# Filler matmuls around the normalized tiles, ScalarE one tile ahead, and the residual stored unscaled

## The edit

TensorE gets filler matmuls, whose results nobody reads, into bank 5: fourteen of 512 columns once the router weights are scaled, and one of 256 columns after the transposes of each chunk. ScalarE normalizes tile t + 1 before it copies out the chunks of tile t. The pass that scaled X1 by ALPHA is gone: X1 is stored as it is, from the time its statistics are done, and the unit matrix that TensorE uses at the end is replaced by one that holds ALPHA on its diagonal, which VectorE writes after the expert loop.

```diff
--- before.py
+++ after.py
@@ -261,6 +261,7 @@
         lnf_b = at(128, 2, D)
         diag0 = at(144, TS, P)
         sq = at(148, D)
+        alpha_ident = at(146.5, P)
         zsum_f, zneg, zvar, zroot = (at(146 + i / 16, TS, 1) for i in range(4))
 
 
@@ -384,7 +385,6 @@
         g5_out = sem("g5_out")
         g5_ready = sem("g5_ready")
         diag_ready = sem("diag_ready")
-        x1_scaled = sem("x1_scaled")
         z_begun = sem("z_begun")
         z_summed = sem("z_summed")
         z_spread = sem("z_spread")
@@ -513,7 +513,7 @@
                 sp.dma_start(row_dram.rearrange("(t p q) d -> t p (q d)", t=TS, q=4)[t], XH[:, t, :]).then_inc(rows_out, 16)
 
             for t in range(TS):
-                sp.wait_ge(x1_scaled, t + 1)
+                sp.wait_ge(x_rstd_need, t + 1)
                 sp.dma_start(x1_dram[t * P:(t + 1) * P, :], X1[:, t, :]).then_inc(x1_out, 16)
 
             sp.wait_ge(x_rstd_need, TS)
@@ -819,6 +819,11 @@
                                           tile_position=(0, q * B))
             mm.then_inc(g5_out, 1)
 
+            def keep_busy(count, width):
+
+                for _ in range(count):
+                    nc.tensor.matmul(bank[5][:, 0:width], ones, wr.rearrange("p k n -> p (k n)")[:, 0:width], start=True, stop=True)
+
             def logits(n):
                 t, q = divmod(n, 4)
                 pe.wait_ge(h_evac, n + 1)
@@ -828,6 +833,7 @@
                 return mm
 
             pe.wait_ge(wr_scaled, 1)
+            keep_busy(14, S)
             for n in range(4 * TS):
                 t, q = divmod(n, 4)
                 if n >= 4:
@@ -837,6 +843,7 @@
                 for i in range(4):
                     mm = nc.tensor.transpose(bank[(0, 1, 6, 7)[n % 4]][:, i * P:(i + 1) * P], XH[:, t, (4 * q + i) * P:(4 * q + i + 1) * P], ident)
                 mm.then_inc(h_out, 1)
+                keep_busy(1, 256)
                 if n >= 2:
                     logits(n - 2)
             logits(4 * TS - 2)
@@ -937,12 +944,12 @@
             pe.wait_ge(diag_ready, 1)
             pe.wait_ge(ye_ready, n_it * 3 + 2)
             pe.sem_inc(step, 1)
-            weighed(0, ident, X1b[:, 0, :], True)
-            weighed(1, ident, X1b[:, 1, :], True)
+            weighed(0, alpha_ident, X1b[:, 0, :], True)
+            weighed(1, alpha_ident, X1b[:, 1, :], True)
             for t in range(TS):
                 if t >= 2:
                     pe.wait_ge(z_summed, t - 1)
-                    weighed(t, ident, X1b[:, t, :], True)
+                    weighed(t, alpha_ident, X1b[:, t, :], True)
                 pe.wait_ge(token_rows_in[t], 16 + 64)
                 weighed(t, diag0[:, t, :], Y[:, t, 0, :], False).then_inc(z_begun, 1)
 
@@ -1148,11 +1155,15 @@
             nc.scalar.copy(lgb, bank[3][:, 0:NG + NE]).then_inc(shift_copied, 1)
             act.wait_ge(g5_out, 1)
             nc.scalar.copy(g5b, bank[4][:, :]).then_inc(g5_ready, 1)
-            for t in range(TS):
+            def normed(t):
+
                 act.wait_ge(x_rstd_ready, t + 1)
                 nc.scalar.activation(XH[:, t, :], X1[:, t, :], ACT.Identity, bias=nmean[:, t, :], scale=rstd2[:, t, :]).then_inc(xh_ready, 1)
-                act.wait_ge(xh_ready, t + 1)
-                nc.scalar.activation(X1[:, t, :], X1[:, t, :], ACT.Copy, scale=ALPHA).then_inc(x1_scaled, 1)
+
+            normed(0)
+            for t in range(TS):
+                if t + 1 < TS:
+                    normed(t + 1)
                 for q in range(4):
                     n = 4 * t + q
                     act.wait_ge(h_out, n + 1)
@@ -1581,8 +1592,8 @@
                     expert_rows(i * 3 + r, ye)
                     gated(i * 3 + r)
             for t in range(TS):
-                o = v.tensor_scalar_mul(diag0[:, t, :], ident, wtok[:, t, 0:1])
-            o.then_inc(diag_ready, 1)
+                v.tensor_scalar_mul(diag0[:, t, :], ident, wtok[:, t, 0:1])
+            v.tensor_scalar_mul(alpha_ident, ident, ALPHA).then_inc(diag_ready, 1)
             expert_rows(n_it * 3, gu)
 
             def summed(t):
```

## The program it belongs to

```python
xl = _ln_affine(ALPHA * xl + mod_l[2][:, None, :] * mix_l, ln_a_g[i], ln_a_b[i])
hl = _modulate(_layernorm(xl), mod_l[3], mod_l[4])
# _hier_moe(h): the router, then the experts
p_g = jax.nn.softmax((h @ w_rg).astype(jnp.float32) + b_rg, axis=-1)
wg, gidx = lax.top_k(p_g, 1)
logit_e = ((h @ w_re).astype(jnp.float32) + b_re).reshape(N, N_GROUPS, EXPERTS_PER_GROUP)
logit_in = logit_e[jnp.arange(N), gidx[:, 0]]
we, eidx = lax.top_k(jax.nn.softmax(logit_in, axis=-1), TOP_K)
...
y_l = _hier_moe(hl.reshape(-1, D), *moe).reshape(hl.shape)
xl = _ln_affine(ALPHA * xl + mod_l[5][:, None, :] * y_l, ln_f_g[i], ln_f_b[i])
```

## Where the time went without the edit

| | |
|---|---|
| median of 3 runs | 2013.08 us (2011.56 to 2014.21) |
| profiled execution | 2012.27 us, its span 2010.4 us |
| granted TensorE clock, mean | 0.912 |
| busy share of the span | TensorE 85%, VectorE 42%, ScalarE 21%, GpSimd 14% |
| chain that ended last, largest lines | weight-load issue (L490) 11%, TensorE L887 10%, TensorE L908 5% |
| mean DMA rate | 253 GB/s |

### Profiler output for the unedited kernel

The page is one execution under the profiler, slowest core; times in us unless marked ns, Lnnn a source line. Parts: engine busy times, 40 slices in busy tenths (PEclk is TensorE's granted clock), DMA queues, the critical chain, the costliest instruction groups (busy, mean ns, idle before and its releaser), DMA issues. The chain is left out here.

```text
span 2010.4 us, 26591 instructions
## 1 busy us (share of the span) xinstructions
PE 1710.8 (85%) x10002; PEld 997.6 (50%) x10003; DVE 837.6 (42%) x1210; ACT 427.9 (21%) x756; POOL 273.5 (14%) x320
## 2 busy tenths in 40 slices
PE   3779999999998989989996748939877939998895
PEld 0258888888876445557885722313222303332232
DVE  5077767622995069973325331202111202222225
ACT  0261123322343156652121300000000000000001
POOL 0000012310052000000002121202111202221120
PEclk8889999999998979999997558969988969999997
DMA  9957778832224220005203549989999998999956
GB/s 403 416 215 311 306 311 343 324 132 84 105 84 174 94 88 1 1 8 211 95 22 147 229 176 400 396 321 397 396 400 396 398 372 327 396 386 399 398 205 251
DMA packets 149133, 508.52 MB, mean 253 GB/s; under 512 B 11920, under 2 KB 11936, under 8 KB 114896
## 3 DMA queue, kind: packets, MB, share of 16 engines
q1 hardware_dynamic: 134096, 448.34, 57.5%
q10 hardware_dynamic: 5088, 35.71, 4.7%
q0 software_dynamic: 9888, 23.64, 3.2%
HBM read 485.07 MB, written 31.74 MB: 257 GB/s over the span
## 5 line engine op out<-in xcount | busy, mean ns | idle before, releaser
L887 PE MATMUL banks<-arena 128*32 128x512 f32 x3072 | 377.7, 641 | 129.7 <-DMA arena<-in_w_up 127.8
L887 PEld LDWEIGHTS banks<-arena 128*32 128x32 f32 x3072 | 99.0, 115 | 363.9 <-issue 361.0
L639 PE MATMUL banks<-lat_high,in_high 128*128 128x512 f32 x576 | 230.1, 399 | 20.2 <-DVE in_low L1211 10.3
L640 PE MATMUL banks<-lat_low,in_high 128*128 128x512 f32 x576 | 227.1, 394 | 0.0
L644 PE MATMUL banks<-lat_high,in_low 128*128 128x512 f32 x576 | 226.9, 394 | 0.0
L1557 DVE COPY arena<-banks 128x512 f32<-128x512 f32 x48 | 33.3, 693 | 451.3 <-PE banks L887 451.3
L908 PE MATMUL banks<-arena 128*32 128x512 f32 x1568 | 179.3, 597 | 2.2 <-DMA arena<-in_w_down 1.1
L1211 DVE TENSOR_TENSOR in_low<-arena,in_high 128x2048 fp32r<-128x2048 f32 x36 | 83.4, 2316 | 176.8 <-ACT in_high L985 176.7
L1239 DVE SCALAR_TENSOR_TENSOR arena<-arena 128x2048 f32<-128x2048 f32 x60 | 141.8, 2364 | 5.4 <-DMA arena<-in_w_mod 3.4
L639 PEld LDWEIGHTS banks<-lat_high,in_high 128*128 128x128 f32 x576 | 109.5, 190 | 41.6 <-DVE in_low L1211 11.8
L644 PEld LDWEIGHTS banks<-lat_high,in_low 128*128 128x128 f32 x576 | 109.1, 189 | 24.0
(11 more groups left out here) (296 smaller groups left out, 2220.3 us busy)
## 6 DMA issues: line engine op xcount, KB each, us to landing
arena<-in_w_mod SPq DMA_DIRECT2D x96, 1024.0 KB, 8.1
arena<-in_w_down SPq DMA_DIRECT2D x88, 1024.0 KB, 14.0
arena<-in_w_gate SPq DMA_DIRECT2D x88, 1024.0 KB
arena<-in_w_up SPq DMA_DIRECT2D x88, 1024.0 KB
arena<-in_w_in ACTq DMA_DIRECT2D x34, 1024.0 KB, 4.8
arena<-in_w_out SPq DMA_DIRECT2D x16, 1024.0 KB, 5.3
arena<-expert_rows SPq DMA_DIRECT2D x16, 512.0 KB, 10.5
arena<-in_x SPq DMA_DIRECT2D x4, 1024.0 KB, 10.2
```

The costliest lines, as they stand in the source:

```text
L639: nc.tensor.matmul(bank[u][:, :], hi, xh, start=first, stop=False)
L640: nc.tensor.matmul(bank[u][:, :], hi, xl, start=False, stop=False)
L887: mm = nc.tensor.matmul(bank[2][i * B:(i + 1) * B, :], xgT[:, k, :], WGU[s][:, c, n, kk * DE:(kk + 1) * DE], start=(k < 2), stop=(k >= KD ...
```

## A guess before measuring

TensorE at a low clock was taken to bound the router stage. After the stall, two chunks by 1116.2, twelve at 1.65 us and two router groups at 0.46 end near 1136, saving 8 to 9 us: 2004 us, range 1999 to 2020.

## On the chip

Run time went up by 0.68%.

| | before | with the change |
|---|---|---|
| median of 14 runs | 2012.9 us | 2025.3 us |
| range | 2008.1 to 2021.8 us | 2022.5 to 2032.8 us |
| ratio, 95% interval | | 1.0068 (1.0057 to 1.0079) |
| profiled execution, its span | 2012.27, 2010.4 us | 2027.58, 2025.7 us |

The kernel became slower by 0.7%, some 12 to 14 us. The change moved lines: the router matmul L826 of before is now L831, the transposes L838 are L844, the normalization L1153 is L1161, the copy-out L1159 is L1170, and L825 are the fillers. A chunk is four transposes, in the changed kernel a filler, and the router matmuls of an earlier chunk, which show as eight instructions of 36 columns.

The account below looks back on a forecast made before the run.

Parts of the forecast that it names:

- The stage is set by TensorE at 1.2 GHz, and its length reaches the end: Router stage: TensorE at clock 0.50 takes about 2.5 us a chunk, sums end at 1144.4, and savings should reach the end.
- Fourteen fillers bridge the wait for the first tile at full clock: Ahead of tile 0: fillers from 1084.9 lift the clock some 6 us after beginning and end near 1100, tile 0 normalized at 1100.4.
- ScalarE's new order stalls TensorE about 5.5 us and the clock drops: At tile 0's first evacuation, ending 1108.6 behind tile 1's normalization: TensorE, out of work near 1103, stalls and its clock drops.
- The clock returns near 1116, and twelve chunks pass at 1.65 us: After the stall: two chunks pass by 1116.2, then twelve more run at 2.4 GHz, 1.65 us each with filler.
- fourteen chunks in all and two router groups of 0.46 us: Rest of the stage after the stall: two chunks, twelve more and two router groups, ending near 1136.
- The rival: Router stage: one small filler does not lift the clock after the stall; sixteen chunks at 3.3 us, 2023 us; slower 0.24.
- The dropped ALPHA pass, the earlier store and the ALPHA matrix lie off the path: Scaling pass, residual store and alpha matrix: claimed to lie off the path that sets the time; no size given.

## Afterwards

### Why the prediction was wrong

The prediction was 2004 us, 1999 to 2020, with 0.60 on faster; the kernel took 2025.3 us, 0.7% more than the 2012.9 us before. The loss arose in one stage, from the end of tile 0's normalization to the end of the last router matmul: 44.0 us before, 56.5 us with the change.

The main cause: each chunk (four transposes, a 256-column filler, eight router matmul instructions of 36 columns) ran with TensorE's clock at 1.2 GHz, where the filler only adds time. A chunk took 3.31 us instead of 2.45, and thirteen chunks make 13 x 0.86 = 11.2 of the stage's 12.5 us. With the chunk fillers taken out the changed kernel took 2016.1 us, 1.0012 of before (0.9991 to 1.0033). The clock was low because ScalarE, told to normalize tile 1 ahead of tile 0's first copy-out, left TensorE idle for 3.58 us just ahead of the first router matmul: the clock fell from 2.4 to 1.2 GHz in that time, and the mix that followed did not bring it back. That it is the idle time and not the mix alone is shown twice. With four more 512-column fillers in that gap and nothing else changed, the clock stayed at 1.00, a chunk took 1.72 us and the kernel 2004.8 us, 0.9954 of before (0.994 to 0.9969). With the gap removed by normalizing tile t + 1 behind the second copy-out of tile t, and no filler added, it took 1999.2 us, 0.9931 (0.9905 to 0.9956).

The rest of the 12.5 us: from the first transpose to the first router matmul it took 8.1 us instead of 2.6, by the stall and the first three fillers, 5.5 us more; and three waits for tiles 1 to 3, which had lengthened the chunks before by 1.4 us each, are gone, 4.2 us less.

Point by point:

- *The stage is set by TensorE at 1.2 GHz, and its length reaches the end.* Right. In both traces the span ends 866.0 us after the last router matmul, and the stage's 12.5 us are close to the 12.4 us between the medians. That time was 866.1 to 869.1 us in the other six kernels traced, so a single trace bears it out to some 3 us.
- *Fourteen fillers bridge the wait for the first tile at full clock.* In part. They took 13.55 us and ended 2.1 us ahead of the tile with the clock at 1.00, but it fell at about 1104, behind that wait, and was back only near 1107.3. So tile 0's first chunks ran mostly at 1.2 GHz, against the prediction, and the fillers ahead brought little: with ScalarE's old order the first router matmul started 4.34 us after the first transpose, and in the kernel before with the chunk fillers alone, without the fourteen, 4.70 us after (one trace of each). The changed kernel without the chunk fillers, but with the fourteen, shows no cost of theirs that its interval could tell from zero.
- *ScalarE's new order stalls TensorE about 5.5 us and the clock drops.* Right in kind. The stall was 3.58 us, because the clock had already fallen and the first three chunks' transposes and fillers took 4.5 us and not some 2.6; without the chunk fillers it was 5.71 us.
- *The clock returns near 1116, and twelve chunks pass at 1.65 us.* Wrong, and this is the step that failed. The only recovery that the prediction had read was one at the start of the expert loop, where TensorE runs 512-column matmuls one behind the other, from 1191.3 us on in the chain of work and at the high clock from about 1197:

```profile
1191.32 9.86 PE banks L887 x64
```

```profile
1196.00:1198.00 2.00, 2.00 (x17) 0.51 (x13) 0.00 (x0) 0.00 (x0) 0.00 (x0) 0.76 1.03 381
```

The chunks are another load: thirteen of them ran for 43 us at 0.50 and did not lift the clock. The same kernel with a 512-column filler in each chunk came back to 1.00 some 13.6 us after the stall in its traced execution and took 2009.5 us at the median, 0.998 of before (0.9961 to 1.0). Where the clock was up, a chunk took 1.71 us, so the 1.65 was well sized.

- *What is left behind the recovery: fourteen chunks in all and two router groups of 0.46 us.* Both miscounted, and the errors cancel. Thirteen chunks and three groups are left when the first router matmul starts, and three groups took 2.76 us at 2.4 GHz, 0.92 each; at the high clock that is some 24 us either way.
- *The rival: the small filler doesn't lift the clock, chunks at 3.3 us, 2023 us.* This is what happened, with its chunk time to 0.01 us. Its sum leaves the stall out (sixteen chunks from the first tile on, a stage of some 54 us where 56.5 was measured), and 2025.3 lies above its 2023. It had a chance of 0.24, and the end of the range, 2020 us, left it out. The trace of before already spoke for it: transposes and router matmuls had kept TensorE busy in 9.76 of 10 us at 0.50, so a high busy share was no sign of a clock about to rise.
- *The dropped ALPHA pass, the earlier store and the ALPHA matrix lie off the path.* No sign against it: behind the last router matmul the traces are equally long, and TensorE's waits for tiles 1 to 3 were the same, 1.51, 1.51 and 0.35 us, in the kernel before with the chunk fillers, which has the ALPHA pass, and in the changed kernel with ScalarE's old order, which has not. None of the three was run alone.

The two parts of the change harm each other. The chunk fillers alone, on the kernel before, took 2018.4 us, 1.0026 (1.0006 to 1.0046): the clock rises in the first chunks, where no router matmul runs yet, and is lost at the third tile. The change with ScalarE's old order took 2015.8 us, 1.0005 (0.9987 to 1.0023). Only fillers and stall together give 2025.3 us. And the idea of a tile ahead was sound where it didn't hold up the copy-out: the 1999.2 us with tile t + 1 normalized behind the second copy-out of tile t are the least of all.

The Trainium skill, TensorE: Matmul & The Clock Gate, section "Loop structure matters more than you think", says that long waits between matmuls send the clock back to its low level, while dense matmuls keep it. The 3.58 us stall, with a clock of 1.00 when it began, 0.68 in the stretch in which it ended and 0.50 behind it, agrees. The same page of the Trainium skill, section "Part 1: The HAM clock gate", has an engine that stays busy come up to 2.4 GHz. Here the rows differ: in the changed kernel TensorE shows 30.00 busy of 30.00 us at 0.50. Had the clock come up, the chunks would have taken 1.7 us and the kernel some 2005 us, as it did with the stall filled. The measurement decides: for this mix the busy column did not tell whether the clock would rise. The Trainium skill, Trainium Kernel Development and Optimization, section "Performance Expectations", calls matmul busy time a bad metric for how close a kernel is to roofline, as matmuls are pipelined. Here it was no measure of the clock either: 30.00 of 30.00 us at 0.50, and with the stall filled 4.00 of 4.00 us at 1.00.

What stays open: the clock at the third tile. With chunk fillers and the old order of ScalarE, a wait of 1.51 us was followed by the low clock in both kernels traced, and an equal one, a tile earlier, was not. Which of the instructions in a chunk keeps the clock from rising was not tried beyond the width of the filler, and no kernel was run with the better order of ScalarE and without the fourteen fillers ahead, so what they add there is not shown. Only one execution of each kernel was traced.

### What to carry to other kernels

A filler pays only where it brings or keeps the high clock; where it does neither it costs twice its time, here 0.86 us a chunk and not 0.43. Look at the granted clock of the stretch where it ran, not at the busy share. Before you move an operation ahead on an engine, find what stands behind it in that engine's order: here a normalization that had to wait 5.5 us for its factors stood ahead of a 0.6 us copy that TensorE needed at once. An idle gap can be closed by moving the operation that causes it (1999.2 us here) or by filling it (2004.8 us). And take the time of a clock's recovery from a stretch with the same mix of instructions, not from a denser one.

### What the runs showed of the hardware

- The same mix can hold the high clock and yet not lift it. Four transposes, one filler of 256 columns and eight 36-column matmuls stayed at 1.00 for over 20 us once it was there (the kernel with the stall filled), and at 0.50 for 43 us once it wasn't (the change).
- With a 512-column filler in the same mix the clock rose from 0.50 to 1.00 while the chunks ran on, 13.6 us after the stall, and stayed for the rest of the stage; the chunk was then 2.14 us, shorter than the 3.31 us with the smaller filler.
- Transposes and 256-column fillers without router matmuls lifted the clock within the first three chunks, some 4 us after they began, even in the kernel before with only those fillers, in which TensorE had been idle for 15.6 us.
- Dense work ahead did not carry the clock over a short wait: after 13.55 us of 512-column fillers and 2.06 us of idle time it fell 0.6 us into tile 0's first chunk (the change). Waits of 0.51 to 0.67 us between chunks at 1.00 were not followed by a fall (the stall filled, and the normalization behind the second copy-out).
- TensorE was busy for 30.00 of 30.00 us at the low clock (the change) and 4.00 of 4.00 at the high one (the stall filled). The busy share did not tell the two levels apart.
